# Halved up-matrix transfers for the last experts, and a bank-by-bank copy of a transposed tile

**Profile.** The page is one execution under the profiler, slowest core; times in us unless marked ns, Lnnn a source line. Parts: engine busy times, 40 slices in busy tenths (PEclk is TensorE's granted clock), DMA queues, the critical chain, the costliest instruction groups (busy, mean ns, idle before and its releaser), DMA issues. The chain is left out here.

```text
span 1735.9 us, 28344 instructions
## 1 busy us (share of the span) xinstructions
PE 1435.5 (83%) x12299; PEld 946.0 (54%) x12299; DVE 668.4 (39%) x1804; ACT 230.0 (13%) x466; POOL 64.3 (4%) x90
## 2 busy tenths in 40 slices
PE   7999798989878897689998999998877666666665
PEld 6645355656545664379866855887444333333332
DVE  3524446222133433313856632433264333333223
ACT  2421312110001111122100121222010000000000
POOL 1300100000000000020100100000000000000000
PEclk9999899999888988889999998998989888888888
DMA  9778599999999999853232142232789999999995
GB/s 340 227 286 341 174 352 374 416 421 415 418 413 416 419 414 427 358 192 142 97 110 97 62 170 97 98 128 79 293 329 425 426 427 428 427 427 426 426 427 235
DMA packets 108939, 528.52 MB, mean 304 GB/s; under 512 B 16552, under 2 KB 35184, under 8 KB 84240
## 3 DMA queue, kind: packets, MB, share of 16 engines
q1 hardware_dynamic: 104448, 522.70, 75.0%
q0 software_dynamic: 1936, 3.92, 1.0%
q10 hardware_dynamic: 2432, 0.10, 0.1%
HBM read 525.64 MB, written 1.06 MB: 303 GB/s over the span
## 5 line engine op out<-in xcount | busy, mean ns | idle before, releaser
L1380 PE MATMUL ps<-weight_ring,e_xT 128*32 128x256 f32 x3456 | 261.0, 468 | 164.1 <-DMA weight_ring<-in_w_up_dram 95.1
L1380 PEld LDWEIGHTS ps<-weight_ring,e_xT 128*32 128x32 f32 x3456 | 142.8, 134 | 279.2 <-issue 236.0
L1640 DVE TENSOR_TENSOR e_g<-e_act_g,ps 128x128 f32<-128x128 f32 x64 | 24.9, 389 | 277.6 <-ACT e_act_g L1463 276.5
L1405 PE MATMUL ps<-weight_ring,e_gT 128*32 128x256 f32 x1728 | 104.4, 382 | 2.7 <-DVE e_gT L1644 1.5
L1463 ACT ACTIVATE e_act_g<-ps 128x128 f32<-128x128 f32 x64 | 17.7, 277 | 633.1 <-PE ps L1380 633.1
L1638 DVE TENSOR_TENSOR e_act_g<-e_act_g,ps 128x128 f32<-128x128 f32 x32 | 9.2, 287 | 230.7 <-ACT e_act_g L1463 230.6
L1380 PE MATMUL ps<-e_third,e_xT 128*32 128x256 f32 x640 | 56.5, 530 | 48.5 <-DMA e_third<-in_w_up_dram 48.5
L990 PE MATMUL ps<-e_nT,e_ctx_w 128*128 128x256 f32 x320 | 76.2, 399 | 4.1 <-DVE e_ctx_gcols L1091 2.3
L1405 PEld LDWEIGHTS ps<-weight_ring,e_gT 128*32 128x32 f32 x1728 | 51.7, 109 | 47.9 <-issue 18.1
L1361 PE MATMUL ps<-e_y,e_GwT 32*128 32x256 f32 x1024 | 73.7, 402 | 2.2 <-DVE e_y L1672 1.6
L1353 PE MATMUL ps<-e_n,e_Gt 128*32 128x256 f32 x1056 | 73.1, 391 | 2.1 <-DVE e_Gt L1564 1.9
(11 more groups left out here) (517 smaller groups left out, 1966.5 us busy)
## 6 DMA issues: line engine op xcount, KB each, us to landing
weight_ring<-in_expert_w_dram SPq DMA_DIRECT2D x96, 2048.0 KB, 19.5
weight_ring<-in_w_in_dram SPq DMA_DIRECT2D x26, 2048.0 KB, 8.5
weight_ring<-in_w_down_dram SPq DMA_DIRECT2D x22, 2048.0 KB, 39.4
weight_ring<-in_w_gate_dram SPq DMA_DIRECT2D x22, 2048.0 KB, 33.4
weight_ring<-in_w_up_dram SPq DMA_DIRECT2D x22, 2048.0 KB, 37.9
weight_ring<-in_w_ada_dram SPq DMA_DIRECT2D x12, 2048.0 KB, 9.6
e_third<-in_w_gate_dram SPq DMA_DIRECT2D x10, 2048.0 KB, 33.3
e_third<-in_w_up_dram SPq DMA_DIRECT2D x10, 2048.0 KB, 37.8
```

The costliest lines, as they stand in the source:

```text
L1380: mm = pe.matmul(ps[32 * j:32 * j + 32, 4, 0:256].rearrange("p (w f) -> p w f", w=2), xT[:, k, :], w13[:, :, k, j * P:(j + 1) * P], start= ...
L1405: mm = pe.matmul(ps[32 * m:32 * m + 32, 5, 0:256], gT[:, j, :], w2[:, j, m * 256:(m + 1) * 256], start=(j == 0), stop=(j == KF - 1))
L1640: dve.tensor_tensor(g[:], spread(act_g[:]), spread(ps[:, 4, P:2 * P]), ALU.mult).then_inc(s_g, 1)
```

**Old kernel.**

| what | us |
|---|---|
| median of three runs | 1733.74 |
| the profiled execution's own time | 1737.64 |
| its span in the trace | 1735.9 |
| TensorE matmuls busy | 1435.5 (83%) |
| VectorE busy | 668.4 (39%) |
| ScalarE busy | 230.0 (13%) |
| DMA queue q1, share of 16 engines | 75.0% |
| matmuls of the up-projection from the ring (L1380), busy | 261.0 |
| TensorE idle before them | 164.1 |
| mean rate of HBM over the span | 303 GB/s |

**Task.**

```python
# experts: silu(x @ w1) * (x @ w3), then @ w2; D_MODEL 1024, D_FF 512
def expert_block(args):
    toks, e = args
    xb = x[toks]
    hb = jax.nn.silu(xb @ w1[e]) * (xb @ w3[e])
    return hb @ w2[e]
...
# end of the second block's mixer
y_a = head_rms_norm(o, hg_norm_g, HG_HEADS) * jax.nn.silu(parts[4])
y_b = head_rms_norm(r, ml_norm_g, ML_HEADS) * jax.nn.sigmoid(parts[10])
y = jax.nn.sigmoid(parts[11]) * (y_a @ w_pa) + jax.nn.sigmoid(parts[12]) * (y_b @ w_pb)
return y @ w_out
```

**Modification.** In the loop over pairs, w1 and w3 of an expert come in four transfers: the first half along the contraction (k 0 to 3) of both, then the second half of both, each with semaphores of its own; TensorE waits for the first halves before k = 0 and for the second halves before k = 4. The down matrix is loaded as before. In the second mixer, ScalarE copies banks 0 and 2 of the transposed `y_m`, VectorE banks 1 and 3, and the first product waits for each k by itself.

```diff
@@ -1217,6 +1217,7 @@
         s_table, s_pad, s_part, s_ptk = sem("block_table"), sem("router_padded"), sem("logit_parts"), sem("parts_taken")
         sems = w["sems"]
         s_w1, s_w3, s_w2 = (sems[x::3] for x in range(3))
+        s_half = [sem(f"second_half_in{j}") for j in range(4)]
         third = sb("third_set", [P, 3, KD * FF]) if SETS == 3 else None
         s_up, s_gather, s_comb, s_xm, s_down = (sem(x) for x in (
             "up_done", "gather_done", "combine_done", "x_scaled", "down_done"))
@@ -1269,6 +1270,16 @@
                 load_expert(i % SETS, bass.ds(i, 1), i - SETS + 1 if i >= SETS else None)
                 if x is not None:
                     x.sp_step(sp, i)
+            def load_last(u, e, done):
+                sp.wait_ge(s_up, done)
+                for half in range(2):
+                    cs = slice(half * KD * FF // 2, (half + 1) * KD * FF // 2)
+                    for which in range(2):
+                        sp.dma_start(c.ring[:, 3 * u + which, cs].rearrange("p (o n) -> p o n", o=1),
+                                     W[which][0, e].rearrange("o (p k) f -> p o (k f)", k=KD)[:, :, cs]).then_inc((sems[3 * u + which], s_half[2 * u + which])[half], 16)
+                sp.wait_ge(s_down, done)
+                load_one(c, sp, sems, u, 2, W, e)
+
             pairs = count(sp)
             er = sp.alloc_register(w["tag"] + "expert")
 
@@ -1278,7 +1289,7 @@
 
             with sp.Fori(0, pairs) as q:
                 for u in range(2):
-                    load_expert(u, expert_of(2 * q + (STATIC + u)), 2 * q + (STATIC + u - 1))
+                    load_last(u, expert_of(2 * q + (STATIC + u)), 2 * q + (STATIC + u - 1))
             if last:
                 o = t["out"].rearrange("b (t p) d -> p (b t) d", p=P)
                 for tt in range(TT):
@@ -1373,9 +1384,17 @@
 
                 pe.wait_ge(s_xT, i + 1)
                 pe.wait_ge(s_g, i + 1)
-                pe.wait_ge(s_w1[u], 16 * q + 16)
-                pe.wait_ge(s_w3[u], 16 * q + 16)
                 for k in range(KD):
+                    if known and k == 0:
+                        pe.wait_ge(s_w1[u], 16 * q + 16)
+                        pe.wait_ge(s_w3[u], 16 * q + 16)
+                    elif not known and k % 4 == 0:
+                        if k == 0:
+                            pe.wait_ge(s_w1[u], 16 * q + (16 * TURNS + 16))
+                            pe.wait_ge(s_w3[u], 16 * q + (16 * TURNS + 16))
+                        else:
+                            pe.wait_ge(s_half[2 * u], 16 * q + 16)
+                            pe.wait_ge(s_half[2 * u + 1], 16 * q + 16)
                     for j in range(4):
                         mm = pe.matmul(ps[32 * j:32 * j + 32, 4, 0:256].rearrange("p (w f) -> p w f", w=2),
                                        xT[:, k, :], w13[:, :, k, j * P:(j + 1) * P],
@@ -1399,7 +1418,7 @@
 
                 pe.wait_ge(s_gT, i + 1)
                 pe.wait_ge(s_xg, i + 2)
-                pe.wait_ge(s_w2[u], 16 * q + 16)
+                pe.wait_ge(s_w2[u], 16 * q + 16 if known else 16 * q + (16 * TURNS + 16))
                 for j in range(KF):
                     for m in range(4):
                         mm = pe.matmul(ps[32 * m:32 * m + 32, 5, 0:256], gT[:, j, :],
@@ -1421,7 +1440,7 @@
             pairs = count(pe)
             with pe.Fori(0, pairs) as q:
                 for u in range(2):
-                    expert(2 * q + (STATIC + u), q + TURNS, u)
+                    expert(2 * q + (STATIC + u), q, u)
             pe.wait_ge(s_Gw, 2 * pairs + (STATIC + 1))
             pe.wait_ge(s_y, 2 * pairs + (STATIC + 1))
             combine()
@@ -1786,6 +1805,7 @@
         s_x, s_xtk, s_cv, s_qk, s_v, s_vtk, s_gate = (sem("ml_" + a) for a in ("qk", "qk_taken", "conv", "qk_silu", "tok", "tok_taken", "gate"))
         s_tri, s_kq, s_mbk, s_mx, s_E, s_pt, s_num, s_r, s_cmb = (sem("ml_" + a) for a in (
             "tri", "kq", "M_row", "max_done", "E", "PT", "num", "r", "combined"))
+        s_ybd = sem("ml_ybT_odd")
         s_yms, s_ymr, s_ym, s_ymt, s_yb = (sem("ml_" + a) for a in ("y_stat", "y_rstd", "y_ready", "y_tr", "ybT"))
         s_fl, s_flt, s_sg, s_B, s_yt, s_out = (sem("mg_" + a) for a in ("filler", "filler_taken", "sigmoids", "B", "yT", "out"))
 
@@ -2096,13 +2116,14 @@
                     k, tt = 2 * b + q // 2, q % 2
                     mm = pe.transpose(ps[:, 4 + b, q * P:(q + 1) * P], y_m[:, tt, k * P:(k + 1) * P], c.ident[:])
                 mm.then_inc(s_ymt, 1)
-            pe.wait_ge(s_yb, 8)
             pe.wait_ge(s_flt, NF)
             for j in range(8):
                 w = arrived(pe, 22 + j // 4) if j % 4 == 0 else w
                 if j >= 4:
                     pe.wait_ge(s_yt, j - 3)
                 for k in range(KD):
+                    if j == 0:
+                        pe.wait_ge((s_yb, s_ybd)[(k // 2) % 2], 2 * (k // 4) + k % 2 + 1)
                     mm = pe.matmul(ps[:, j % 4, 0:T], w[:, k, (j % 4) * P:(j % 4 + 1) * P], ybT[:, k, :], start=(k == 0), stop=(k == KD - 1))
                 mm.then_inc(s_B, 1)
             pe.wait_ge(s_yt, 8)
@@ -2199,7 +2220,7 @@
                 take_filler(f)
             for x in range(2):
                 act.activation(pre[:, x], pre[:, x], ACT.Sigmoid).then_inc(s_sg, 1)
-            for b in range(4):
+            for b in (0, 2):
                 act.wait_ge(s_ymt, b + 1)
                 for x in range(2):
                     act.activation(ybT[:, 2 * b + x, :].rearrange("p (r q) -> p q r", r=ROWS),
@@ -2453,6 +2474,11 @@
                     ins = dve.scalar_tensor_tensor(y_m[:, tile, hv], y_m[:, tile, hv], mstat[:, 1, tile * MH + a:tile * MH + a + 1],
                                                    gate_m[:, tile, hv], ALU.mult, ALU.mult)
                 ins.then_inc(s_ym, 1)
+            for b in (1, 3):
+                dve.wait_ge(s_ymt, b + 1)
+                for x in range(2):
+                    dve.tensor_copy(ybT[:, 2 * b + x, :].rearrange("p (r q) -> p q r", r=ROWS),
+                                    ps[:, 4 + b, x * T:(x + 1) * T].rearrange("p (q r) -> p q r", r=ROWS)).then_inc(s_ybd, 1)
             dve.wait_ge(s_sg, 1)
             dve.wait_ge(s_flt, NF)
             link(dve.tensor_tensor(A[:, 0:4], A[:, 0:4], pre[:, 0, 0:4], ALU.mult))
```

**After the run.** Change in run time: -0.45%.

The changed kernel takes 1728.36 us in the median of eight runs (1724.79 to 1733.5), the kernel before 1736.69 us in eight runs (1732.36 to 1741.99). The ratio is 0.9955 with a 95% interval of 0.9939 to 0.9970: 0.45% faster, or 7.8 us of 1736.69 (5.2 to 10.6 us). The profiled execution of the changed kernel took 1730.02 us, its span is 1728.3 us.

A forecast was written before the change was run, and what follows sets the result against it. The prediction took the bound to be three places where TensorE stands still before work that everything later follows; savings of 3.3 + 3.0 + 3.1 = 9.4 us led to 1724.6 us, range 1721.5 to 1730.

The forecast's parts named there:

- three terms: Savings at the second expert stage's end, the first's end and the second mixer: 3.3 + 3.0 + 3.1 = 9.4 us.
- The end of the kernel: Second expert stage's end: down-projection starts 3.3 us earlier; the down matrix, arriving until about 1717.5, allows at most 4.5 us.
- The second mixer: Product starts after the first copy, about 1188.4 instead of 1191.60; nearly all of 3.1 us is kept.
- The step that it is slower than the copies: Second mixer: the product chasing the copies is slower than they are, so nearly all of 3.1 us is kept.
- the step that the transfer-bound stage passes the gain on whole: Behind the second mixer: the next experts' loads wait for its product, so the transfer-bound stage moves too; 3.1 us.
- The first expert stage: First stage's end: half of the last expert's 6.00 us up-projection is saved, 3.0 us, and all later work moves.
- The fear of a low clock: Behind both last experts: gather, combine and down-projection (4.1 us) double; in the slower case, about 1741 us, chance of slower 0.03.
- Slower transfers: Halved transfers, 16.8 MB over four experts, move a fifth slower, about 8 us; in the slower case, chance of slower 0.03.

**Why the prediction was right, and where it was off.**

The forecast was 1724.6 us (1721.5 to 1730), as the sum of three terms, 9.4 us. Taken from the 1733.74 us of the first three runs that gives 1724.3, so 1724.6 is 0.3 off its own sum. Measured are 1728.36 us against 1736.69, ratio 0.9955 (0.9939 to 0.9970), thus 7.8 us less.

**The main cause** of the gain is overlap at three places where TensorE waited for the last of several parts: half of the last expert's up-projection now runs ahead of the last bytes, in both expert stages, and the second mixer's product starts after one copy instead of eight. Each part alone gave 0.9984 (halves in the first stage; 0.9970 to 0.9999), 0.9982 (halves in the second; 0.9967 to 0.9998) and 0.9992 (the copy; 0.9976 to 1.0007), which multiply to 0.9958, near the whole change's 0.9955. Going by these ratios the parts are worth 2.8, 3.1 and 1.4 us, each give or take 2.6, too wide to size a term; the sizes below are from the traces. With the four transfers kept but one wait for all of them, and the old copy, the ratio was 0.9995 (0.9981 to 1.0010): the transfers by themselves bring nothing measurable, the earlier start does.

**The end of the kernel: 3.3 us foreseen, 4.2 found.** From the last landing of up matrices to the end of the span the five traces with one wait there took 21.7 to 22.4 us (the kernel before 22.3 and 22.2), the three with halves 18.0 us each. The mechanism was as said, half of the up-projection ahead of the last bytes and the down matrix as the bound. All three ran the second half at 2.4 GHz, 32 matmuls in 1.93 us, after a gap of only 1.3 to 1.7 us behind the first half, and then waited 0.98 to 1.00 us for the down matrix. Two sizes were off. The forecast let the down matrix arrive at about 1717.5 and allowed 4.5 us; in the DMA records of that trace it landed at 1718.33, which allowed 3.5, and the down-projection did start 3.5 us earlier against the up matrices' landing (4.87 us behind it instead of 8.38). And the forecast stopped at the down-projection's start. Before the change VectorE, still busy with other work of the step, scaled its result 0.99 us late; now this work fits into the wait for the down matrix and the result is scaled 0.13 us after the down-projection. In the first pair of traces the scaling came 4.4 us earlier against the landing, 3.5 from the down-projection's earlier start and 0.9 from this, which the forecast didn't have. For the same reason the new wait costs little: VectorE was free only 0.24 to 0.25 us before it got the result, so an earlier down matrix would have brought no more than that.

**The second mixer: 3.1 us foreseen, 3.7 found.** The product starts 6.26 us after the transposes begin instead of 9.21, 2.95 us earlier. The step that it is slower than the copies and never waits for them again holds: it took 29.55 to 30.37 us, with the old copy 30.4 to 30.6. That last difference, which the forecast didn't have, is its first part at half clock being shorter: from the product's start TensorE was granted 1.2 GHz for about 5.6 us in the kernel before, 5.1 us in the changed kernel's first trace and 3.4 us with the copy alone. The next experts' loads are issued 36.65, 35.85 and 35.84 us after the transposes in the three traces with the new copy, 39.7 to 39.9 in the five without. From there to the last landing it is 490.6 to 491.6 us in all eight, which confirms the step that the transfer-bound stage passes the gain on whole.

**The first expert stage: 3.0 us foreseen, 0.7 found. This is the step that failed.** The forecast took the landing time of the last bytes as fixed and halved the up-projection behind them. From expert 29's start to the last combine's end the traces with halves there took 40.37, 40.05 and 40.41 us, the kernel before 40.97 and 40.81 and the kernel with the copy alone 41.29. Half of the mechanism is there: behind the last bytes the work is 3.34 to 3.64 us instead of 5.84 to 6.30, 2.5 us less. But the last bytes came 1.6 us later: 16.3 us after expert 30's, before 14.7, and expert 30's own came 0.15 us later. This isn't the price of more transfers, since the second stage's landings are 14.8 us apart with halves, and since a kernel whose first stage had whole transfers showed 16.1 us too. What moved the landing is one DMA engine falling 1.5 us back, together with the fetch of a 16,384-byte instruction packet that took 1.07 to 1.08 us. Such a step of one engine goes with each of 40 packets of that size in this part of the eight traces (three more came when every engine but the last had finished, and moved nothing), and in 73 other pairs of successive loads no engine moved by more than 0.06 us. Four of five packets meet an engine that isn't the last, and only the fifth moves a landing. In the kernel before it fell 3.8 us behind the last landing that the up-projection waits for, in the changed kernel 7.6 us ahead of it, each time in both traces of the kernel. That the fetch holds the engine up rests on this one-to-one match; no run moved the fetch and nothing else, and why it comes at another moment is open.

The 0.7 us are the stage's own share. With halves in this stage alone the kernel's time fell by 2.8 us (0.2 to 5.2), so what the halves here are worth to the whole kernel isn't settled: TensorE's clock behind the stage could add to it, as the last section says.

Two statements of the Trainium skill bear on this. "Runtime: NRT & Kernel Launch", section "Instruction fetch mechanics", says that each engine's instructions are refilled in blocks of 16 KiB over DMA, at a cost that is mostly hidden; the packet size agrees with the traces, and with each packet one DMA engine's loads came 1.5 us later here, which is hidden from a wait unless that engine finishes last. "DMA: Bandwidth & Descriptors", section "Why a DMA increments its semaphore by 16 and not by 1", says that the engines of one transfer finish independently and that only the full count means that all has landed; the traces agree, with 5.4 to 7.3 us between the first and the last engine of one transfer at the first expert stage's end.

**The fear of a low clock** behind the split up-projection didn't come true: behind both last experts gather, combine and down-projection took 1.07 to 1.20, 1.15 and 1.93 us in the changed kernel's trace, before 1.05, 1.15 and 1.93. In the first stage the clock was low earlier, under both halves: TensorE had been idle for 4.2 us before the first half, and for 1.3 us between them. **Slower transfers**, the other way to lose, didn't come either: 426 GB/s against 427, and 0.15 us per expert.

By the traces the three terms sum to 0.7 + 3.7 + 4.2 = 8.6 us, which lies in the measured interval of 5.2 to 10.6 us. The difference to 7.8 can't be assigned: single executions differ by more, in part for a reason given below. That the forecast of 9.4 came within 1.6 us of the measured gain is in part luck: 2.3 us too much in the first stage stand against 0.9 and 0.6 too little in the two other places.

**What to carry to other kernels.**

Where a stage is bound by transfers, only what runs behind its last byte counts: split the last awaited load, not all of them (each expert split cost 0.15 us here), and let the work start on the first part; then look at once at what lands next and at what the other engines still have to do, for one of them sets the new limit. Price such a step from the landing of the last DMA engine, and don't take this moment as fixed when code changes. A wait for all eight copies ahead of a product that reads them one by one is worth splitting when the copies keep ahead of the product, and an engine that is idle then can take half of them (whether its help was needed here, no run shows).

**What the runs showed of the hardware that was not expected.**

- The sixteen DMA engines drift apart while loads follow each other without a break, in steps that go with instruction fetches (one engine, 1.5 us for 16,384 bytes, 1.0 us for 8,192). From 675 us to the last expert the last engine finished each load 5.4 to 5.8 us behind the first, and the stage's last load 6.9 to 7.3 us. A semaphore wait sees the last one only, and the queue's mean rate hides it.
- The granted clock makes traces of the same work differ in steps. From the end of the first expert stage to the second mixer's last transposes, which no edit touches, the eight traces took 444.6 to 449.4 us. One step of it: from the first product of the second mixer to the next group of products it is 62.26 us in four traces and 63.95 to 64.4 us in the four others, among them both of the kernel before. In the first of these two PEclk is 0.50 from 748 to 752 us and 0.82 in the next 4 us, in the changed kernel's first trace 0.74 and then 1.00. This is as large as one part of the change, and part of why the ratios of 12 runs have intervals 0.3% wide. It may not be chance alone: all three traces with halves in the first stage have the short form, of the five without them only the one with the copy alone. Eight traces don't settle whether the halves bring it about; if they did, they would be worth 1.7 to 2.1 us more than the 0.7 us of their own stage.
- A burst of 32 matmuls for the up-projection takes 1.93 us at 2.4 GHz and 3.64 us at 1.2 GHz. After a gap of 1.3 to 1.7 us it ran at the full clock in the second stage and at the low one in the first, where the gap before the first burst had been 4.2 to 4.6 us instead of 2.5 to 2.7.
